# An mLSTM input stage: gate-basis sums on GpSimd, a ones product inside a projection, and a product of the last tile moved

## What was changed

- VectorE orders its first work anew: the scalings of the input go ahead of most additions of squares.
- The product with ones moves from ahead of the first z projection to inside it, after two of its eight contraction tiles.
- VectorE keeps the three multiplications for the gate columns; the seven additions behind them go to GpSimd.
- GpSimd builds basis tile 0, the gate columns and tiles 1 and 2 at the start, and each further tile n + 3 behind the mixed weights of tile n + 2. Its weights for the next stage are made at tile 13 in place of the start.
- For the last tile (15) the third middle product is issued where the fourth stood, and the fourth goes behind the first token products. VectorE's last z sum and ScalarE's gate on z go behind the convolution there.

```diff
@@ -694,11 +694,13 @@
             last.then_inc(A.fill[0], c.up(A.fill[0]))
             c.skip(A.free[0])
             pe.wait_ge(ones_ready, c.next(ones_ready))
-            pe.wait_ge(squares_summed, c.next(squares_summed))
             c.skip(squares, KD)
-            for a in range(2):
-                last = mm(bank[a][:, 0:HALF], ones_f[:], sq[:, 0, a * HALF:(a + 1) * HALF], start=True, stop=True)
-            last.then_inc(G.fill[0], c.up(G.fill[0]))
+
+            def input_squares():
+                pe.wait_ge(squares_summed, c.next(squares_summed))
+                for a in range(2):
+                    last = mm(bank[a][:, 0:HALF], ones_f[:], sq[:, 0, a * HALF:(a + 1) * HALF], start=True, stop=True)
+                last.then_inc(G.fill[0], c.up(G.fill[0]))
 
             def stage_a(j, end=False):
 
@@ -723,21 +725,25 @@
                     last_x = end and s == 1
                     if first:
                         plain_z(s)
+                    elif last_x:
+                        third_product(n, s)
                     else:
                         fourth_product(n, s)
                     if not last_x and not (first and s == 0):
                         first_product(n + 1, 1 - s)
                     pe.wait_ge(basis_ready, c.next(basis_ready))
-                    if isinstance(n, int) and n == 0:
-                        pe.wait_ge(basis_x_ready, 1)
-                    if (due := c.all(prod_sum)) is not None:
+                    if (due := c.all(prod_sum, ahead=3 if last_x else 0)) is not None:
                         pe.wait_ge(prod_sum, due)
                     pe.wait_ge(A.free[0], c.all(A.free[0]))
                     to_tokens(n, s, 0, xin[s])
-                    if first and s == 0:
+                    if last_x:
+                        fourth_product(n, s, 4)
+                    elif first and s == 0:
                         plain_x(1)
-                    elif not last_x:
+                    else:
                         middle_products(n + 1, 1 - s)
+                        if not (end and s == 0):
+                            third_product(n + 1, 1 - s)
                     pe.wait_ge(xcs_ready, c.next(xcs_ready))
                     to_tokens(n, s, 1, xcs[s])
                     if not last_x and not (first and s == 0):
@@ -748,6 +754,8 @@
                 if (due := c.all(A.free[1])) is not None:
                     pe.wait_ge(A.free[1], due)
                 for k in range(KD):
+                    if s == 0 and k == 2:
+                        input_squares()
                     last = tokens(work[1], ring[:, 2 * s + 1, k, :], xn[:, k, :], k == 0, k == KD - 1)
                 last.then_inc(A.fill[1], c.up(A.fill[1]))
                 c.skip(A.free[1])
@@ -786,6 +794,8 @@
                 product(1, w_mix[s][:, 1], x_mix[:, 1], True, prod_mm)
                 pe.wait_ge(A.free[1], c.all(A.free[1]))
                 product(2, w_mix[s][:, 0], x_mix[:, 0], True, prod_mm)
+
+            def third_product(n, s):
                 if isinstance(n, int) and n == 2:
                     pe.wait_ge(pool_mixed, 5)
                 product(3, w_mix[s][:, 2], x_mix[:, 2], True, prod_mm)
@@ -797,9 +807,9 @@
                 product(1, w_mix[s][:, 3], xh[:, lower, HALF:T], True, A.fill[0])
                 c.skip(A.free[0])
 
-            def fourth_product(n, s):
+            def fourth_product(n, s, sums=3):
                 pe.wait_ge(w_in[2 * s + 1], c.next(w_in[2 * s + 1], step=16))
-                pe.wait_ge(prod_sum, c.all(prod_sum, ahead=3))
+                pe.wait_ge(prod_sum, c.all(prod_sum, ahead=sums))
                 if isinstance(n, int) and n == 2:
                     pe.wait_ge(pool_mixed, 6)
                 product(3, ring[:, 2 * s + 1, lower, :], x_mix[:, 3], False, A.fill[1])
@@ -1442,14 +1452,20 @@
                         act.wait_ge(A.bfill[2], due)
                     if (due := c.all(xc_kept, ahead=-1)) is not None:
                         act.wait_ge(xc_kept, due)
-                    act.wait_ge(A.free[1], c.next(A.free[1]))
-                    nc.scalar.activation(zs[s], zs[s], ACT.Silu).then_inc(zs_ready, c.up(zs_ready))
+                    def gate_z():
+                        act.wait_ge(A.free[1], c.next(A.free[1]))
+                        nc.scalar.activation(zs[s], zs[s], ACT.Silu).then_inc(zs_ready, c.up(zs_ready))
+
+                    if not (end and s == 1):
+                        gate_z()
                     if not (isinstance(n, int) and n == 0) and not (end and s == 1):
                         act.wait_ge(prod_mm, c.next(prod_mm))
                         nc.scalar.activation(p1_kept, quarter[0], ACT.Copy).then_inc(prod_kept, c.up(prod_kept))
                         c.skip(prod_mm, 4)
                     act.wait_ge(conv_done, c.next(conv_done))
                     nc.scalar.activation(xcs[s], acc[s], ACT.Silu).then_inc(xcs_ready, c.up(xcs_ready))
+                    if end and s == 1:
+                        gate_z()
                     for q in (A.bfill[2], tail_kept, xc_kept):
                         c.skip(q)
             stage_a(0)
@@ -1773,42 +1789,32 @@
                 v.memset(xin[s][:, 0:HIST], 0.0).then_inc(dve_own, c.up(dve_own))
             dve.wait_ge(vec_in, c.next(vec_in, step=16))
 
-            def add_square(k):
-                dve.wait_ge(squares, c.next(squares))
-                raised = squares_summed if k == KD - 1 else dve_own
+            def add_square(k, done=None):
                 op = v.tensor_tensor(sq[:, 0, :], sq[:, 0, :], sq[:, k, :], ALU.add)
-                op.then_inc(raised, c.up(raised))
+                op.then_inc(done or dve_own, 1 if done else c.up(dve_own))
 
             for k in range(KD):
                 dve.wait_ge(x_in[k // 2], c.all(x_in[k // 2], ahead=1, step=16))
                 op = v.tensor_scalar(xn[:, k, :], x_a[:, k, :], vec[:, V_AN + k:V_AN + k + 1], None, ALU.mult)
                 op.then_inc(normed, c.up(normed))
                 if k == 1:
-                    c.skip(squares)
-                if k >= 2:
+                    dve.wait_ge(squares, 2)
+                    add_square(1)
+                if k == 3:
+                    dve.wait_ge(squares, 3)
                     dve.wait_ge(dve_own, c.all(dve_own))
-                    add_square(k - 1)
-            dve.wait_ge(dve_own, c.all(dve_own))
-            add_square(KD - 1)
+                    add_square(2)
+            c.skip(squares, KD)
+            for k in range(3, KD):
+                dve.wait_ge(squares, k + 1)
+                dve.wait_ge(dve_own, c.all(dve_own))
+                add_square(k, squares_summed if k == KD - 1 else None)
             dve.wait_ge(base_in, c.all(base_in, ahead=3, step=16))
             dve.wait_ge(const_in, c.all(const_in, ahead=4, step=16))
 
             for q, w in enumerate((wq_c[:, 0:NI], wk_c[:, 0:NI], wv_c)):
                 op = v.tensor_tensor(gprod[:, q], gqkv[:, q], w.unsqueeze(3).to_broadcast([P, NI, 4, G8]), ALU.mult)
-                op.then_inc(dve_own, c.up(dve_own))
-            dve.wait_ge(dve_own, c.all(dve_own))
-            for q in range(3):
-                op = v.tensor_tensor(gprod[:, q, :, 0:2], gprod[:, q, :, 0:2], gprod[:, q, :, 2:4], ALU.add)
-                op.then_inc(dve_own, c.up(dve_own))
-            dve.wait_ge(dve_own, c.all(dve_own))
-            for q in range(2):
-                op = v.tensor_tensor(gprod[:, q, :, 0], gprod[:, q, :, 0], gprod[:, q, :, 1], ALU.add)
-                op.then_inc(dve_own, c.up(dve_own))
-            op = v.tensor_tensor(basis[:, 0, :, P:VG], gprod[:, 2, :, 0], gprod[:, 2, :, 1], ALU.add)
-            op.then_inc(dve_own, c.up(dve_own))
-            dve.wait_ge(dve_own, c.all(dve_own))
-            op = v.tensor_tensor(basis[:, 1, :, P:VG], gprod[:, 0, :, 0], gprod[:, 1, :, 0], ALU.add)
-            op.then_inc(basis_x_ready, c.up(basis_x_ready))
+                op.then_inc(basis_x_ready if q == 2 else dve_own, c.up(basis_x_ready if q == 2 else dve_own))
             invert(rstd[:])
 
             def slot_free(s, ahead):
@@ -1862,6 +1868,8 @@
                 dve.wait_ge(prod_mm, c.next(prod_mm))
                 dve.wait_ge(prod_sum, c.all(prod_sum))
                 v.tensor_tensor(u4, quarter[2], u2, ALU.add).then_inc(prod_sum, c.up(prod_sum))
+
+            def lower_right(s):
                 dve.wait_ge(prod_mm, c.next(prod_mm))
                 dve.wait_ge(prod_sum, c.all(prod_sum))
                 stored(s)
@@ -1901,7 +1909,10 @@
                             plain_z(s)
                     else:
                         finish_x(s)
-                        finish_z(s)
+                        if last_x:
+                            lower_right(s)
+                        else:
+                            finish_z(s)
                     dve.wait_ge(tap0, c.next(tap0))
                     for tap in range(1, TAPS):
```

(58 more changed lines are left out.)

## The program it belongs to

```python
u = rmsnorm(x, norm_w) @ w_in                  # (640, 1024) @ (1024, 4096)
x_in, z = u[..., :MLSTM_INNER], u[..., MLSTM_INNER:]
xc = jax.nn.silu(causal_conv(x_in, buf, conv_w, conv_b))
q, k, v = headwise(xc, w_q), headwise(xc, w_k), headwise(x_in, w_v)   # 4x4 blocks
g = q @ w_gates[:MLSTM_INNER] + k @ w_gates[MLSTM_INNER:2*MLSTM_INNER] + v @ w_gates[2*MLSTM_INNER:] + b_gates
...                                            # scan, out projection, attention layer
y = (hn + skip * xc) * jax.nn.silu(z)
```

## The kernel as it stood

| what | us |
|---|---|
| median of 3 runs | 1061.47 (1061.41 to 1062.22) |
| the profiled execution: its time, its span | 1060.94, 1059.1 |
| TensorE matmul busy in the span | 1032.9 (98%) |
| VectorE, ScalarE, GpSimd busy | 510.4, 261.1, 264.6 |
| stage A: from the start to about | 300 |

### Profiler output for the unedited kernel

The page is one execution under the profiler, slowest core; times in us unless marked ns, Lnnn a source line. Parts: engine busy times, 40 slices in busy tenths (PEclk is TensorE's granted clock), DMA queues, the critical chain, the costliest instruction groups (busy, mean ns, idle before and its releaser), DMA issues.

```text
span 1059.1 us, 12304 instructions
## 1 busy us (share of the span) xinstructions
PE 1032.9 (98%) x4480; PEld 669.5 (63%) x4480; DVE 510.4 (48%) x1152; ACT 261.1 (25%) x542; POOL 264.6 (25%) x322
## 2 busy tenths in 40 slices
PE   7999999999979999999999999999999999999997
PEld 5677777777755453544535777777666666656667
DVE  7965444545467576684665522244232334243215
ACT  3212121212154242232421000011222324242220
POOL 4752424333113224142222073311110110100000
PEclk9999999999989999999999999999999999999999
DMA  7224332433184989979798322212211111212202
GB/s 266 96 79 154 106 122 79 153 114 128 66 329 161 351 325 350 355 299 352 300 375 325 144 80 80 79 41 100 86 50 40 48 34 63 95 56 71 71 8 100
DMA packets 44641, 162.30 MB, mean 153 GB/s; under 512 B 4844, under 2 KB 9196, under 8 KB 35632
## 3 DMA queue, kind: packets, MB, share of 16 engines
q1 hardware_dynamic: 44592, 161.65, 42.1%
HBM read 104.42 MB, written 57.21 MB: 153 GB/s over the span
## 4 chain that ended last, share of the span: by engine, by line
PE 64%; DVE 4%; POOL 1%; ACT 0%; issue 0%; DVEq 0%; POOLq 0%
PE work_b L668 11%; PE work_a L668 7%; PE work_a L995 6%; PE work_b L1211 5%; PE bank L1081 5%; PE work_a L892 3%; PE bank L962 3%; PE work_b L945 2%; PE work_b L1081 2%; PE work_a L1281 2%; PE bank L1256 2%; DVE arena L2117 2%; PE bank L1386 1%; PE work_a L1241 1%; PE work_a L1081 1%; PE work_a L971 1%
## 5 line engine op out<-in xcount | busy, mean ns | idle before, releaser
L2117 DVE SCALAR_TENSOR_TENSOR arena<-arena,bank 128x512 f32<-128x512 f32 x128 | 87.1, 743 | 63.6 <-PE bank L962 63.6
L668 PE MATMUL work_b<-arena,ring 128*128 128x320 f32 x384 | 107.6, 433 | 0.0
L668 PEld LDWEIGHTS work_b<-arena,ring 128*128 128x128 f32 x384 | 71.5, 190 | 27.7
L995 PE MATMUL work_a<-arena 128*128 128x512 f32 x128 | 64.4, 615 | 2.7 <-ACT arena L1545 2.7
L765 PE MATMUL work_a<-arena 128*128 128x320 f32 x224 | 64.9, 433 | 0.6 <-DVE arena L1887 0.6
L765 PE MATMUL work_a<-arena,ring 128*128 128x320 f32 x224 | 64.9, 433 | 0.4 <-DVE arena L1835 0.4
L765 PE MATMUL work_b<-arena 128*128 128x320 f32 x224 | 62.6, 432 | 0.0
L668 PE MATMUL work_a<-arena,ring 128*128 128x320 f32 x192 | 54.6, 444 | 6.4 <-DMA ring<-in_stream 6.4
L2597 POOL COPY arena<-arena 32x640 f32<-32x640 f32 x20 | 16.6, 832 | 162.9 <-ACT arena L1662 156.7
L765 PEld LDWEIGHTS work_b<-arena 128*128 128x128 f32 x224 | 42.6, 190 | 17.7
L765 PEld LDWEIGHTS work_a<-arena 128*128 128x128 f32 x224 | 41.5, 190 | 16.2 <-issue 0.7
(11 more groups left out here) (336 smaller groups left out, 1828.3 us busy)
## 6 DMA issues: line engine op xcount, KB each, us to landing
ring<-in_stream SPq DMA_DIRECT2D x66, 512.0 KB, 3.4
arena<-in_c SPq DMA_DIRECT2D x32, 1024.0 KB, 8.1
out_s_c<-arena SPq DMA_DIRECT2D x32, 1024.0 KB, 5.6
v_scratch<-arena SPq DMA_DIRECT2D x16, 320.0 KB, 4.0
k_scratch<-arena SPq DMA_DIRECT2D x16, 320.0 KB, 3.3
z_scratch<-arena SPq DMA_DIRECT2D x16, 320.0 KB, 3.4
arena<-k_scratch SPq DMA_DIRECT2D x4, 1280.0 KB, 12.5
arena<-z_scratch SPq DMA_DIRECT2D x4, 1280.0 KB, 9.4
```

Of the source, the lines that this page charges most:

```text
L668: done = mm(halves(buf)[:, a, :], lhs, rhs[:, a * HALF:(a + 1) * HALF], start=first, stop=last)
L995: last = mm(pair_bank[q % 2], kh[:, q, t, :], vh[:, :, t, :], start=t == 0, stop=t == NP - 1)
L2117: op = v.scalar_tensor_tensor(ct[s % CS][:, g, :], ct[s % CS][:, g, :], decb[:, h, b:b + 1], bank[g][:, :], ALU.mult, ALU.add)
```

## A guess before measuring

The prediction took TensorE to bound the input projection stage, with only its few waits to win. Start 2.0, last tile's order 2.15 and clock 0.6 sum to 4.75 us less: 1056.7 us, range 1054.6 to 1059.2.

## On the chip

New time over old: 0.9956, so close to no change.

| what | before | after |
|---|---|---|
| median of 6 runs, us | 1061.44 (1059.65 to 1065.30) | 1056.36 (1055.96 to 1060.01) |
| profiled execution: time, span | 1060.94, 1059.1 | 1055.96, 1054.2 |
| mean granted clock of the profiled span | 0.993 | 0.999 |

The change is faster by 5.1 us: the ratio is 0.9956, 95% interval 0.9943 to 0.9969. The whole interval lies beyond 0.2% of the time.

What follows compares the result with a forecast made beforehand.

Steps and rivals of the forecast that it cites:

- only the two ends of the stage could give anything: Input projection stage: TensorE computes nearly all the time, so only its few waits can be won.
- forecast 2.15 us: Stage's end: third product leaves the path ahead of the last tile's x; its chain starts 2.15 us earlier.
- 0.6 us for the clock: Product behind the stage's last wait: a shorter idle brings back part of 1.3 us lost to half clock; 0.6 counted.
- the 1.3 us that the forecast drew from: Stage's end: the product behind the wait took 2.63 us, its twin before it 1.32 us; part of 1.3 us may return.
- the shift should pass through the next stage: Next stage: its order is kept, so the time won before it should pass through.
- forecast 2.0 us: Stage's start: TensorE's removed waits sum to 1.8 us, with small change 2.0 us.
- waits of 0.8, 0.4 and 0.6 us: Stage's start: TensorE's waits for the first scaled x, the second x and the mixed input, all to end.
- what held the reciprocal: Start, VectorE: reciprocal began at 22.33 us behind the gate additions; with those on GpSimd it can start 1.2 us earlier.
- as estimated (4 to 5): Start: GpSimd's gate additions take 4 to 5 us from 19 us, within the limit of about 26.5 us.
- Less of GpSimd beside its convolution: Start, VectorE: with its lead, this should end waits of 0.4 and 0.6 us for second x and mixed input.
- The wait for the mixed input: Stage's start: TensorE's wait of 0.6 us should end, VectorE being ahead and less disturbed by GpSimd.
- The forecast slower outcome: GpSimd's late gate additions hold the first token product, longer idle halves TensorE's clock; about 1065 us, slower chance 0.03.

## Looking back

### Why the prediction was right: the last tile's order and a start without GpSimd's burst

**The main cause.** By the medians, of the 5.1 us 2.6 us come from the new order of the last tile (that order alone, on the kernel before, took 1058.31 us against 1060.89; interval 1.3 to 4.2 us) and 2.0 us from the new start, that is all the rest of the change (alone it took 1059.08 against 1061.10; interval 0 to 2.9 us). TensorE computes without a break from 60 to 285 us, so only the two ends of the stage could give anything, as forecast.

**The last tile, forecast 2.15 us and 0.6 us for the clock.** The forecast said that with the third product taken out of the way of the last x, and the fourth put into the wait of 3.2 us, the chain of x, convolution and activation starts 2.15 us earlier and a wait near 1.1 us is left. The wait is 1.15 us. The last token products start 3.4 us earlier in the profile after, of which 1.3 us were there before the last tile and 2.1 us are the order's.

**The clock, where the size was a guess.** Behind a wait of 3.2 us ten token products took 2.63 us and ten transposes 2.29 us, behind 1.15 us of wait they took 1.43 and 1.25 us: the first pair is half clock (1.2 GHz), the second full (2.4 GHz). The granted clock of the stretch from 285 to 300 us rose from 0.90 to 1.00. That the idle makes it was shown by the kernel before with a useless product of 2.15 us in the wait: the token products started where they had, but took 1.43 us, and the next stage's first key projection came 1.7 us earlier. In all, half clock stood behind the wait of 3.2 us in both profiled executions that have it, and full clock in all six with a wait near 1.1 us. The forecast had put 0.6 us on this; in the whole time the added product brought 0.4 us (ratio 0.9993, interval 0.9979 to 1.0006), so 0.6 us is compatible and not shown. The local gain was larger than the 1.3 us that the forecast drew from, since it left out the transposes, and less of it arrived.

The Trainium skill, TensorE: Matmul & The Clock Gate, Part 1, says that the engine's clock is throttled by default and that activity releases it. The runs here agree: the shorter idle kept it at full level.

**Where a part of the clock's gain goes.** The forecast said that the shift should pass through the next stage. Nearly all of it does in the profile, but a faster TensorE meets other waits there. Before, a stretch at half clock (granted 0.50 from 322 to 324 us) hid GpSimd's sums of weights; after, TensorE waits 1.8 us for them, in three pieces (total, times, longest, from 0 to 340 us):

```profile
PE work_b L885 <- POOL arena L2575: 1.8, 3, 0.8
```

Its lead shrinks from 5.1 us at the first key projections to 4.8 us at 322 us. And half clock can come back behind these three pieces. With the product with ones put back ahead of the second projection, a profiled execution of 1059.73 us (median 1056.21) shows it; TensorE's timeline there:

```profile
320.33 0.38 PE L885 MATMUL work_b<-ones_f,arena 128*128 128x1 f32 x2 [0.48 <-POOL arena L2575]
321.19 1.02 PE L885 MATMUL work_b<-ones_f,arena 128*128 128x1 f32 x4 [0.48 <-POOL arena L2575]
322.07 2.05 PE L981 MATMUL work_a<-arena 128*128 128x512 f32 x2
323.92 1.92 PE L945 MATMUL work_b<-arena 128*128 128x512 f32 x2
```

and the kernel after, in an execution of 1055.96 us:

```profile
321.79 0.61 PE L885 MATMUL work_b<-ones_f,arena 128*128 128x1 f32 x4 [0.48 <-POOL arena L2575]
322.26 1.10 PE L981 MATMUL work_a<-arena 128*128 128x512 f32 x2
323.20 1.02 PE L945 MATMUL work_b<-arena 128*128 128x512 f32 x2
```

The waits are the same, the products behind them take 2.05 or 1.10 us. The granted clock was 0.50 from 322 to 326 us in the first of the two, 1.00 in the second, and the first lost 3.2 us against the second between 321 and 329 us. What decides between the two with equal waits is open; half clock stood near 322 us in the kernel before too, and in the one with all basis tiles at the start, though that one had kept full clock behind its last tile. That one stretch can account for the executions that stand about 3 us above the rest of their kernel: 8 of 29, in the kernel after and in those with the ones product in front, with the gate additions on VectorE and with the last tile's order alone (there 1060.8 and 1061.4 against 1057.5 to 1058.5). Three of the eight have a profile, one of each of the three varied kernels, and all three show it (the same product took 2.05 us); of the other five there is no timeline.

**The start, forecast 2.0 us.** The median agrees, 2.0 us with the start alone, but its interval (0 to 2.9 us) would have fitted many forecasts, and the steps behind the sum did not all hold, so the close number is in part luck. The forecast removed waits of 0.8, 0.4 and 0.6 us; what went in the profiles is the first two and a third of the last, 1.4 of 1.8 us. The two profiles show only 1.3 us before the last tile, since the first weights landed 0.85 us later in the one after. The wait of 0.8 us is a doubtful witness there: with the old start and only the last tile's order new, late weights (7.2 us) and a slow first projection (11.57 us) made it vanish too. The clean pair is the kernel with all basis tiles at the start, which has the rest of the new start and weights at 6.50 us: its first token products start at 26.82 us without a wait, against 27.60 us behind 0.78 us of wait in the kernel before (weights at 6.41 us). Two of the reasons given for the gain were weighed wrongly:

- The gate additions on VectorE were named as what held the reciprocal. In the kernel before they were: its root ended at 19.2 us and the reciprocal started at 22.33. It waits for the root now, and starts 1.3 us earlier, counted from the first matmul. GpSimd does them in 4.0 us, as estimated (4 to 5). But the change makes the root later as well, since the product with ones moved into the projection. With only these additions back on VectorE the reciprocal of the profiled execution still started 0.06 us behind the root, and the kernel took 1057.01 us, 0.65 us more, with overlapping intervals: that moving them gained anything here is not shown. With the ones product in front again the reciprocal started at 20.00 us, but the kernel took 1056.21 us, no less that shows, since the projection ahead of the first token products sets their start.
- "Less of GpSimd beside its convolution" was named in passing, and the new start cannot do without it. With all basis tiles at the start, and everything else as after, the kernel took 1061.54 us (one of twelve executions 1056.23): VectorE's first tap was held for 6.20 us (0.76 us in the kernel after, 1.88 us in the one before), until the last of GpSimd's back-to-back products. Since the gate additions and a wait of 2.6 us for their inputs stand ahead of the burst on GpSimd, it ended at 33.9 us there; in the kernel before it ended at 29.8 us. With the additions moved and the tiles not, the new start was a loss by the medians (1061.54 against 1058.31 us with the last tile's order alone), and it used up all that the last tile's order gave. So most of the 5.2 us is a loss that moving the tiles avoids, not a gain over the kernel before.

The wait for the mixed input was forecast to go; it fell only from 0.6 to 0.4 us. In both kernels GpSimd's subtraction of 2.9 us holds the tap beside it for 2.9 us; the wait itself is for VectorE's own two subtractions ahead (2.66 and 1.50 us), which the change leaves alone. The forecast slower outcome had GpSimd's additions end too late for the first token products; they end at 23.35 us, 3.8 us ahead of them.

The Trainium skill, SBUF — State Buffer, Who interferes with whom, says that a VectorE instruction with two inputs in SBUF contends with a GpSimd instruction that reads SBUF, and that what they contend for is an exclusive lock. The 6.20 us agree in part: the tap ends 0.6 us after GpSimd's run of products, about its usual 0.75 us. But the tap got in between none of fifteen products that started beside it, while in the kernel before VectorE's multiplications, also with two inputs, and the same GpSimd products both got on, each slower. Which of the two happens, the measurement has to say.

**What stays open.** The two parts add to 4.6 us, the whole is 5.1; the difference is inside the intervals. The gain of the start was not split further: neither the basis tiles moved alone, on the kernel before, nor the new order of VectorE's first work alone was tried.

### What to carry to other kernels

Where an engine is busy without a break, look at the two ends of the stage: work that is due anyway belongs in its last wait, and out of the way of the chain that the wait is for. A wait costs more than its length if the clock falls behind it, and a product that no one needs, put into the wait, shows in a profile whether it does; but follow that gain into the next stage before counting it. When small operations go to GpSimd, look at what its queue then does beside VectorE's operations with two inputs: a burst that was harmless can move under them.

### What the runs showed that was not expected

- A VectorE operation of 0.75 us was held for 6.20 us by a run of GpSimd products of 0.40 us each, back to back from 23.1 us; it did not get in between two of them. A VectorE reciprocal (4.15 us, one input) beside the first 2.6 us of the same burst was not lengthened at all.
- Not every VectorE operation with two inputs is held so. In the kernel before, the multiplications for the gate columns (0.88 us each, 0.68 us in the kernel after, where GpSimd stands idle beside them) ran beside the same GpSimd products, which took 0.84 us in place of 0.40: both got on, each slower. Why the tap did not is open. The lines of the kernel before:

```profile
16.67 0.88 DVE L1797 TENSOR_TENSOR arena<-arena,wq_c 128x512 f32<-128x512 f32 x1
...
16.97 0.84 POOL L2427 TENSOR_TENSOR arena<-bdmask,arena 128x128 f32<-128x128 f32 x1
...
17.48 0.88 DVE L1797 TENSOR_TENSOR arena<-arena,wk_c 128x512 f32<-128x512 f32 x1
...
17.78 0.84 POOL L2427 TENSOR_TENSOR arena<-bdmask,wk_s 128x128 f32<-128x128 f32 x1
```

- TensorE's first projection of 32 matmuls took 10.35 to 11.57 us in the profiled executions with the same instructions. Some of its first matmuls' weight loads were 0.53 us apart, with six such gaps in the kernel before and ten with the last tile's order alone, and about 0.27 us apart behind them. The wider spacing is that of half clock elsewhere (the product of 4.08 us at a granted clock of 0.58), though the row of the granted clock reads 1.00 at the start. The Trainium skill, TensorE: Matmul & The Clock Gate, What's actually happening, says that the number of slow matmuls at a kernel's start varies from run to run, and the different lengths agree.
- The first weights landed between 6.4 and 7.9 us after the start, with the same list of transfers. A profile's start can thus lie 1 us off that of another, so a change there is better read as a distance from the first matmul, and a wait that is gone there may only be covered by late weights.
